# A hybrid encoder trunk on one core: a new order of work at the entry of the state-mixing layer, and products moved from GpSimd to VectorE

### What does this kernel compute?

```python
xm = h[:, :, None, :] + xx[:, :, None, :] * mu
xr, xw, xk, xv, xa, xg = [xm[:, :, i] for i in range(6)]
r = xr @ w_rkv[0]
k = xk @ w_rkv[1]
v = xv @ w_rkv[2]
w_log = -jax.nn.softplus(-(w0 + jnp.tanh(xw @ w1) @ w2)) - 0.5
decay = jnp.exp(-jnp.exp(w_log.astype(F32)))
a = jax.nn.sigmoid(a0 + (xa @ a1) @ a2)
g = jax.nn.sigmoid(xg @ g1) @ g2
kk = hs(k * k_k).astype(F32)
kk = kk / jnp.maximum(jnp.sqrt(jnp.sum(kk * kk, axis=-1, keepdims=True)), 1e-12)
k = k * (1 + (a - 1) * k_a)
...
bonus = jnp.sum(hs(r) * hs(k) * r_k, axis=-1, keepdims=True) * hs(v)
```

### Which lines change?

GpSimd no longer multiplies in this layer: the four products (`A` by the inverse decays, `K` by the gain, `K` by the inverse decays, `R` by the decays) are on VectorE, three of them over four tiles in one instruction, as are the factors' product and the decays on them. The gate's mix (into `VV` now, not `K`) comes behind the first mix, and its low-rank product behind the first main product; six low-rank rows come ahead of the first product, and the others are dealt out behind products 1, 2 and 3. ScalarE loads the table of Tanh early through a one-column activation. Slab 5 is split ahead of the third mix, slab 6 within it. Fillers, fans and bonus sums stand at other products. The waits follow the new order.

```diff
--- before.py
+++ after.py
@@ -489,6 +490,12 @@
         cqn_done, lat_parts, kc_rope, latf_done, head_roped = map(sem, "cqn_done lat_parts kc_rope latf_done head_roped".split())
 
 
+
+        ROWS_AFTER = {-1: [(m, a) for m in range(3) for a in range(2)],
+                      1: [(m, a) for m in (3, 4) for a in range(2)] + [(m, 2) for m in range(3)],
+                      2: [(m, a) for m in (5, 6) for a in range(2)] + [(m, 2) for m in (3, 4)],
+                      3: [(7, a) for a in range(2)] + [(m, 2) for m in (5, 6, 7)]}
+        ROW_AT = {row: z + 1 for z, row in enumerate(row for i in (-1, 1, 2, 3) for row in ROWS_AFTER[i])}
 
         CHUNKS = 5
         PREP = ("J0", "J1", "J2", "J3", "T0", "T1", "vt0", "vt1")
@@ -758,16 +765,6 @@
                     store(o_[name][0, 0].rearrange("(k q) -> k q", q=128), shot[8 * z:8 * z + 8, :])
 
                 state = i_["state_b_wkv"][0, 0].rearrange("(q e) i j -> e i q j", e=2)
-                for m in range(KD):
-                    pool.wait_ge(gain_done, m + 1)
-                    pool.tensor_tensor(A[:, m, :], A[:, m, :], XX[:, m, :], ALU.mult)
-                    pool.wait_ge(kk_used, m + 1)
-                    chain(pool.tensor_tensor(K[:, m, :], K[:, m, :], sq[:, m % 2, :], ALU.mult))
-                    pool.tensor_tensor(K[:, m, :], K[:, m, :], XX[:, m, :], ALU.mult)
-                    pool.wait_ge(rkv_evac, KD + m + 1)
-                    if m == 0:
-                        pool.wait_ge(decay_done, 1)
-                    pool.tensor_tensor(R[:, m, :], R[:, m, :], HN[:, m, :], ALU.mult).then_inc(keys_done, 1)
                 pool.wait_ge(keys_done, KD)
                 for e in range(2):
                     pool.dma_start(SSi[64 * e:64 * e + 64, :, :], state[e]).then_inc(state_in, 16)
@@ -1343,28 +1340,34 @@
                 for z in range(2):
                     tiles = range(4 * z, 4 * z + 4)
                     for k in tiles:
-                        pe.wait_ge(lora_mix, 9 * z + k % 4 + 1)
+                        pe.wait_ge(lora_mix, 5 * z + k % 4 + 1)
                         low_rank(4, L1, narrow, HN, k, opens=k == 0)
-                    pe.wait_ge(lora_mix, 9 * z + 5)
+                    pe.wait_ge(lora_mix, 5 * z + 5)
                     for k in tiles:
                         low_rank(4, L1X, narrow, XX, k, closes=k == KD - 1)
-                    for k in tiles:
-                        pe.wait_ge(lora_mix, 9 * z + 6 + k % 4)
-                        low_rank(6, L1, wide, K, k, opens=k == 0, closes=k == KD - 1)
                 pe.wait_ge(shift_set, 1)
-                pe.transpose(psum[3][0:16, 0:128], sho[:, :], ident).then_inc(shift_turned, 1)
-
-                def lora_rows(m):
-                    if m == 0:
-                        pe.wait_ge(shift_out, 1)
-                        pe.wait_ge(lora_in, 96)
-                        pe.wait_ge(lora_act, 3)
-                    if m >= 2:
-                        pe.wait_ge(lora_evac, 3 * m - 3)
-                    for a in range(3):
+                pe.transpose(psum[1][0:16, 0:128], sho[:, :], ident).then_inc(shift_turned, 1)
+                keep(4, 7)
+
+                def wide_low_rank():
+                    for k in range(KD):
+                        pe.wait_ge(lora_mix, 11 + k)
+                        low_rank(4, L1, wide, VV, k, opens=k == 0, closes=k == KD - 1)
+
+                def low_rank_rows(i):
+                    for m, a in ROWS_AFTER[i]:
+                        if i < 0 and m == 0 and a == 0:
+                            pe.wait_ge(lora_in, 96)
+                            pe.wait_ge(lora_act, 2)
+                        if m == 0 and a == 2:
+                            pe.wait_ge(lora_act, 3)
+                        if m >= 2:
+                            pe.wait_ge(lora_evac, ROW_AT[m - 2, a])
                         r_ = (slice(0, 64), slice(64, 128), slice(0, 128))[a]
                         pe.matmul(psum[(2, 5)[m % 2] + a][:, 0:T], L2[r_, int(a == 2), 128 * m:128 * m + 128], (LTg if a == 2 else LT)[r_, :],
                                   start=True, stop=True).then_inc(lora_out, 1)
+
+                low_rank_rows(-1)
 
                 def key_sums(m):
                     if m == 0:
@@ -1387,35 +1390,36 @@
                     pe.matmul(psum[6 + m % 2][:, 0:T], C("headsum"), xn[:, m % 2, :], start=True, stop=True).then_inc(hs_done, 1)
 
                 sums_at = {5: (0, 1), 6: (2, 3), 7: (4, 5), 8: (6, 7)}
-                fans_at = {12: (0, 1), 13: (2, 3, 4), 14: (5, 6, 7)}
-                bonus_at = {18: (0,), 19: (1,), 20: (2,), 22: (3, 4), 23: (5, 6, 7)}
+                fans_at = {13: (0, 1), 14: (2, 3, 4), 15: (5, 6, 7)}
+                bonus_at = {20: (0, 1), 23: (2, 3, 4, 5, 6, 7)}
                 for i in range(24):
                     n, j = s0 + i // 2, i // 8
-                    if i == 10:
-                        keep(8, 6)
                     ready(n)
                     if i >= 2:
                         pe.wait_ge(rkv_evac, i - 1)
+                    if i == 1:
+                        pe.wait_ge(shift_out, 1)
                     xh, xl = ((XH, XL), (XH2, XL2), (XH, XL))[j]
 
                     def mixed(k):
-                        if i == 0:
-                            keep(2 if k else 6, 7)
+                        if i == 0 and k > 4:
+                            keep(2, 7)
                         pe.wait_ge(mix_done, KD * j + k + 1)
 
                     product(psum[i % 2][:, 0:T], n, 128 * (i % 2), lambda k: xh[:, k, :], lambda k: xl[:, k, :],
                             before=mixed if i % 8 == 0 else None)
-                    if i < 4:
-                        lora_rows(2 * i)
-                        lora_rows(2 * i + 1)
+                    if i == 0:
+                        wide_low_rank()
+                    elif i < 4:
+                        low_rank_rows(i)
                     for m in sums_at.get(i, ()):
                         key_sums(m)
                     for m in fans_at.get(i, ()):
                         keep({2: 2, 4: 1, 7: 6}.get(m, 0), 6)
                         key_fans(m)
                     for m in bonus_at.get(i, ()):
-                        if m in (4, 7):
-                            keep(8 if m == 7 else 3, 2)
+                        if m == 2:
+                            keep(8, 2)
                         bonus_sums(m)
 
                 HALF = (slice(0, 64), slice(64, 128))
@@ -2078,6 +2082,8 @@
                 s0 = first_slab[layer, "mix"]
                 done = done_after[s0 - 1]
                 split_hi(s0 + 1)
+                act.wait_ge(still_set, 1)
+                act.activation(spare[:, :], still[:, 0:1], ACT.Tanh)
 
                 def high(j, k):
                     act.wait_ge(mix_raw, KD * j + k + 1)
@@ -2090,17 +2096,16 @@
                 def middle(a):
                     r_ = (slice(0, 64), slice(64, 128), slice(0, 128))[a]
                     act.wait_ge(lora_mid, 1 + a // 2)
-                    act.activation((LTg if a == 2 else LT)[r_, :], psum[4 + a // 2 * 2][r_, 0:T], (ACT.Tanh, ACT.Copy, ACT.Sigmoid)[a]
+                    act.activation((LTg if a == 2 else LT)[r_, :], psum[4][r_, 0:T], (ACT.Tanh, ACT.Copy, ACT.Sigmoid)[a]
                                    ).then_inc(lora_act, 1)
 
-                def lora_rows(m):
-                    for a in range(3):
-                        act.wait_ge(lora_out, 3 * m + a + 1)
-                        ps = psum[(2, 5)[m % 2] + a][:, 0:T]
-                        if a < 2:
-                            act.activation((LW, A)[a][:, m, :], ps, ACT.Sigmoid, bias=vcol(("b_w0", "b_a0")[a], m)).then_inc(lora_evac, 1)
-                        else:
-                            act.copy(G[:, m, :], ps).then_inc(lora_evac, 1)
+                def low_rank_row(m, a):
+                    act.wait_ge(lora_out, ROW_AT[m, a])
+                    ps = psum[(2, 5)[m % 2] + a][:, 0:T]
+                    if a < 2:
+                        act.activation((LW, A)[a][:, m, :], ps, ACT.Sigmoid, bias=vcol(("b_w0", "b_a0")[a], m)).then_inc(lora_evac, 1)
+                    else:
+                        act.copy(G[:, m, :], ps).then_inc(lora_evac, 1)
 
                 def tile(i):
                     act.wait_ge(mm_done, done + i + 1)
@@ -2118,27 +2123,38 @@
 
                 def key_gain(m):
                     if m >= 2:
-                        act.wait_ge(keys_done, m - 1)
+                        act.wait_ge(gain_used, m - 1)
                     act.activation(sq[:, m % 2, :], A[:, m, :], ACT.Identity, scale=vcol("b_k_a", m), bias=onemka[:, m:m + 1]).then_inc(gain_done, 1)
 
                 def gate_scale(m):
                     act.wait_ge(bonus_out, m + 1)
                     act.activation(G[:, m, :], G[:, m, :], ACT.Copy, scale=vcol("b_ln_w", m)).then_inc(gate_done, 1)
 
+                highs(0, 0, 2)
                 middle(0)
-                high(0, 0)
                 middle(1)
```

(125 more changed lines are left out.)

### What does the profiler show before the change?

How to read it: one execution, slowest core, us unless ns; L and a number is a source line. 1 busy time by engine, 2 the same in 40 slices (tenths; PEclk the granted TensorE clock), 3 DMA queues, 4 the chain that set the end, 5 groups by cost and what they waited for, 6 DMA issues and landing times.

```text
span 1653.2 us, 36557 instructions
## 1 busy us (share of the span) xinstructions
PE 1609.4 (97%) x13805; PEld 1537.0 (93%) x13805; DVE 1137.8 (69%) x1989; ACT 841.4 (51%) x1593; POOL 711.1 (43%) x695
## 2 busy tenths in 40 slices
PE   8989999999999999999999999999999999999998
PEld 8879999997898999999999877999999878999997
DVE  6967777537587567777755766777765796777743
ACT  5465555534653333555543474566533464655533
POOL 5644666200065211466611351466611764566500
PEclk9999999999999999999999999999999999999999
DMA  5415556453230004555455321555445513555443
GB/s 188 163 52 147 149 145 166 137 149 104 82 123 8 11 4 135 153 146 144 138 147 172 118 80 51 151 152 152 136 140 159 154 53 102 153 146 145 133 143 105
DMA packets 331820, 203.97 MB, mean 123 GB/s; under 512 B 7816, under 2 KB 327448, under 8 KB 331584
## 3 DMA queue, kind: packets, MB, share of 16 engines
q1 hardware_dynamic: 329200, 195.45, 41.0%
q0 software_dynamic: 1776, 5.60, 1.0%
q10 hardware_dynamic: 736, 1.41, 0.2%
HBM read 198.95 MB, written 3.39 MB: 122 GB/s over the span
## 4 chain that ended last, share of the span: by engine, by line
PE 79%; DVE 8%; POOL 5%; ACT 4%; issue 3%; DMA 1%; SPq 0%; DVEq 0%; POOLq 0%; ACTq 0%
PE bank L980 22%; PE bank L982 22%; PE bank L981 22%; PE bank L1438 4%; DVE lo L2349 2%; ACT hi L1785 2%; POOL lo L688 1%; PE bank L992 1%; PE bank L1366 1%; DVE SC L2566 1%; POOL qsin L708 1%; PE bank L1337 1%; PE bank L1034 1%; POOL K L766 1%; PE bank L966 1%
## 5 line engine op out<-in xcount | busy, mean ns | idle before, releaser
L980 PE MATMUL bank<-XH,hi 128*128 128x320 f32 (+1 forms) x1912 | 599.0, 313 | 2.6 <-issue 1.2
L2349 DVE TENSOR_TENSOR lo<-raw,hi 128x2048 fp32r<-128x2048 f32 (+2 forms) x193 | 408.3, 2116 | 271.1 <-ACT hi L1785 271.1
L982 PE MATMUL bank<-XH,lo 128*128 128x320 f32 (+1 forms) x1912 | 590.7, 309 | 0.0
L981 PE MATMUL bank<-XL,hi 128*128 128x320 f32 (+1 forms) x1912 | 590.7, 309 | 0.0
L1785 ACT ACTIVATE hi<-raw 128x2048 fp32r<-128x2048 f32 (+2 forms) x201 | 352.1, 1752 | 74.1 <-PE bank L982 65.4
L980 PEld LDWEIGHTS bank<-XH,hi 128*128 128x128 f32 (+1 forms) x1912 | 358.7, 188 | 12.6 <-issue 7.2
L981 PEld LDWEIGHTS bank<-XL,hi 128*128 128x128 f32 (+1 forms) x1912 | 358.8, 188 | 1.3
L982 PEld LDWEIGHTS bank<-XH,lo 128*128 128x128 f32 (+1 forms) x1912 | 358.7, 188 | 0.0
L737 POOL TENSOR_TENSOR upad<-upad,rpad 128x656 f32<-128x656 f32 x88 | 147.7, 1678 | 204.3 <-ACT upad L1906 204.3
L980 PE MATMUL bank<-GH,hi 128*128 128x320 f32 x704 | 218.6, 311 | 1.8 <-DVE lo L2349 1.8
L741 POOL COPY ust<-upad 128x4 f32 (+1 forms) x176 | 214.1, 1247 | 13.5 <-POOL upad L737 13.0
(11 more groups left out here) (396 smaller groups left out, 2317.0 us busy)
## 6 DMA issues: line engine op xcount, KB each, us to landing
raw<-in_f_w_up SPq DMA_DIRECT2D x176, 512.0 KB, 5.0
raw<-in_f_w_down SPq DMA_DIRECT2D x64, 704.0 KB, 4.7
raw<-in_b_w_rkv SPq DMA_DIRECT2D x12, 1024.0 KB, 5.1
raw<-in_a_w_in SPq DMA_DIRECT2D x11, 1024.0 KB, 5.6
raw<-in_a_w_out SPq DMA_DIRECT2D x8, 1024.0 KB, 5.2
raw<-in_b_w_out SPq DMA_DIRECT2D x4, 1024.0 KB, 6.1
raw<-in_c_w_out SPq DMA_DIRECT2D x4, 1024.0 KB, 5.2
raw<-in_a_w_in SPq DMA_DIRECT2D x6, 512.0 KB, 4.5
```

The source lines that it names most:

```text
L980: pe.matmul(out, a, xh(k), start=(start and k == 0), stop=False)
L981: pe.matmul(out, a, xl(k), start=False, stop=False)
L982: last = pe.matmul(out, b, xh(k), start=False, stop=(stop and k == kt - 1))
L2349: dve.tensor_tensor(lo[n % 2][:, 0:w_], raw[n % 2][:, 0:w_], hi[n % 2][:, 0:w_].bitcast(F32), ALU.subtract).then_inc(w_lo, 1)
```

### How fast was the old version?

| what | us |
|---|---|
| median of three runs | 1652.77 |
| the profiled execution, its own time | 1655.15 |
| span of its trace | 1653.2 |
| TensorE busy over the span | 1609.4 |
| stretch of the mixer, first normed scale to the recurrence's first matmuls | 379.76 to 519.63 |
| VectorE busy from 379.7 to 540, of 160.3 | 115.84 |
| GpSimd busy from 470 to 500, of 30 | 29.29 |
| VectorE: the gate's mix into `K`, eight ops | 3.9 |
| VectorE: decays on the factors and bonus rows (L2702, L2704, L2710), 24 ops | 16.7 |

### What did the forecast say?

The prediction took the change to act where TensorE streams the 24 products of the three mixes. It summed 4 us at the entry and 3 from GpSimd's chain, less 2 at the tail, to 5 us won: 1648 us, range 1641 to 1655.

### Did it help?

The edit hardly moved the run time (+0.48%).

The kernel became slower: 1662.0 us (median of 5 runs) against 1655.2 us for before in the same comparison, a ratio of 1.0048 (95% interval 1.0036 to 1.0059). All of it arises in the changed layer, as the traces show when their times are counted from the same point in both, the first normed scale of the mixer (379.76 us before, 379.32 after). Behind the opening of the recurrence the kernels are the same; that stretch took 1131.3 to 1135.8 us in the eleven profiles of this case, so that the opening shows the change better than a profile's whole time.

The account below looks back on a forecast made before the run.

Parts of the forecast that it names:

- the entry: First mix and first product: mixing starts about 4.4 us earlier, low-rank rows replace fillers; 3 to 5 us won, summed as 4.
- GpSimd's chain: GpSimd's products, 470.23 to 499.27, for which VectorE's key work waits; moving them to VectorE wins 3 us.
- the tail: Behind the last product: six bonus sums trail at VectorE's pace, about 1.6 us each, where three did; 2 us given back.
- This wait: Ahead of product 14: TensorE will wait, as VectorE has some 24 us of work between products 7 and 14.
- VectorE's load: VectorE taking GpSimd's products: about level, 15.8 us against 7.3, with about as much got back in decay and bonus-row ops.
- 0.48 us for an undisturbed multiply: VectorE's multiply over 320 columns: 0.48 us undisturbed, 0.92 us beside GpSimd.
- The rival in the prediction: VectorE, alone on the path, brings weight remainders of slabs 9 to 11 late, bonus tail adds: 1657 us; slower given 0.15.

Follow-up runs that it names:

- the late part of the change alone: Kernel before, with VectorE making GpSimd's products and the change's fans, bonus sums (six behind the last product) and late VectorE order: 1661.7 us, ratio 1.0043.
- The late part with four sums in the tail: Kernel before, with GpSimd's products on VectorE and the change's late order, but four bonus sums behind the last product: 1656.4 us, ratio 0.9996.
- The entry alone: Changed kernel with GpSimd's products, VectorE's late order, fans and bonus sums put back as before: 1657.3 us, ratio 1.0012.
- the sums spread: Changed kernel with four bonus sums behind the last product in place of six, VectorE's rows made earlier, fewer tail fillers: 1658.4 us, ratio 1.0017.

### Why was the prediction wrong?

The prediction was 1648 us, faster, from 4 us won at the entry of the layer, 3 us won by taking GpSimd's chain of products (29 us long) away, and 2 us given back by more bonus sums at the end. The kernel took 1662.0 us, against 1655.2 before. Points in time below are counted from the layer's first normed scale; the layer's 24 large products are numbered 0 to 23.

The main cause of the measured outcome is the tail. Six bonus sums stand behind the last of the 24 products, where three stood, and the later ones each have to wait for VectorE to use an earlier sum and make the next row. From the end of the last product to the recurrence the kernel needs 9.9 us in place of 4.1. That is 5.8 of the 6.7 us by which the recurrence opens later (146.5 in place of 139.8), while the last product itself ends only 0.9 us later. With four sums there in place of six, and VectorE's rows made earlier to suit, the late part of the change, on the entry of before, took 0.9996 of the time of before (0.9985 to 1.0008), against 1.0043 with six; the whole change took 1.0017 with four, against 1.0048.

The miss is larger than the loss, 5 us forecast as won against 6.7 lost. By the end of the last product 7 us were to be won, and 0.9 were lost: the two gains failed, and they make 7.9 us of the miss; the size of the tail makes the other 3.8. The terms one by one:

- The tail was foreseen in kind: six sums at about 1.6 us each where three stood. Its turn was sized well (1.45 us measured), but the sum put 2 us on it. Three more turns are 4.8 us at its own price, no row gives the 2 us, and 5.8 were measured. In the tail the clock fell to 0.50, so that the last two sums and the first two steps of the recurrence (1.90 and 1.60 us in place of 1.08 and 0.93) ran slower; with fillers that held the clock at 1.00 the tail still took 9.4 us.
- That 3 us come from GpSimd's chain was wrong. It stood in the chain of waits, but TensorE was streaming beside it all the while, so that the last product did not end much sooner without it: it ended at 135.7 us before, and at 134.8 with the late part of the change alone, which has three bonus sums fewer ahead of it. The late part with four sums in the tail also does without the chain, and it won nothing (0.9996). The profile before told so: TensorE was busy 29.9 of the 30 us from 470 to 500 in the trace's own time, only 2.1 of them with fillers.
- That the entry wins 4 us was wrong. VectorE's first mix does begin 3.7 us earlier, but the gate's mix only moved behind it: VectorE's scans (the running sums of the decays, much further on) end at 87.5 us in place of 87.3. TensorE gains for a while, product 4 starts 1.0 us earlier and product 13 2.8, for the gate's low-rank product moved from a wait onto the path. All of it is given back ahead of product 14, where TensorE waits 3.5 us for ScalarE, which has the evacuation of product 12 queued behind an Exp that waits for these scans. This wait had been foreseen, but the sum has no term for it. The clock falls behind it, product 14 takes 5.3 us in place of 3.8, and it ends at 96.3 us in place of 96.2. The entry alone, with the late part of before, took 1.0012 (1.0001 to 1.0023).
- That VectorE's load stays level was right: from the remainder of slab 7 to the last bonus product it worked 47.5 us before and 45.6 after. The Trainium skill, "GPSIMD Engine Reference", section "Specifications", says that GpSimd shares its SBUF interfaces with VectorE and contends with instructions that have two SBUF inputs; the traces agree, with 1.15 to 1.22 us for a 320-column multiply of two SBUF inputs beside GpSimd and 0.48 without it. The prediction read its 0.48 us for an undisturbed multiply from one that takes an operand from PSUM and took as long beside GpSimd; that it fits the others too is luck.
- The rival in the prediction, late weight remainders with the tail on top, for 1657 us, had the right side and put the smaller thing first: TensorE waits 1.0 us for remainders in all of the stretch.

Why the entry alone costs 2 us and is not neutral is shown by one trace and no experiment. There TensorE runs out of work 2.2 us ahead of a small matmul (the third fan) that waits for VectorE, its clock falls to the lower level, and product 14 ends 3.3 us later than before; the recurrence opens 2.2 us later. The entry alone with fillers in this gap was not run. In three of the eight profiles with the new entry the granted clock is down in the first product too (0.79 from 395 to 403 us in the trace's time with the sums spread, 1.00 in the profile of the change), which puts all that follows 1.5 us later. The entry has fewer fillers, but putting them back there was not tried.

### What carries over to other kernels?

Look at what stands behind the last long matmul: small matmuls that take turns with another engine cost a whole turn each there (1.45 us here), and little between long products, where the other engine is ahead (two of them took 0.8 us in all between products 20 and 21 here). An engine in the chain of waits is worth removing only if the engine that sets the end idles for it; if that one streams throughout, removal moves the wait. A new order of the same work on an engine does not bring what stands behind all of it any sooner (here VectorE's scans, at 87.5 us in place of 87.3). When waits are filled and the time stays, count what the setting engine still has to do in order.

### What did the runs show of the hardware?

TensorE's clock is not fixed by the kernel's order of work alone. The two kernels with the late part on the entry of before are the same up to product 14 and idle alike ahead of it (1.37 and 1.39 us), and yet the clock held in one profile and fell in the other, where product 14 took 5.3 us in place of 3.8 (470 to 474 us, first with six sums at the end, then with four):

```profile
470.00:474.00 4.00, 2.63 (x17) 1.96 (x17) 2.37 (x3) 3.97 (x4) 0.00 (x0) 1.00 0.35 110
```

```profile
470.00:474.00 4.00, 2.61 (x12) 2.13 (x11) 1.66 (x3) 3.97 (x5) 0.00 (x0) 0.76 0.51 159
```

The key heads (VectorE's normed keys) end 1.5 us later in the second. The Trainium skill, "TensorE: Matmul & The Clock Gate", section "What's actually happening", names two levels, 1.2 and 2.4 GHz, and says that the point at which the clock rises after a start varies from run to run. The traces agree on the levels, with 0.50 and 1.00; the variation that these two profiles show is of a fall behind a short gap in the middle of a kernel, of which that sentence does not speak. A gap of 1.4 us is thus a risk in this kernel and not a fixed price. Part of the spread between executions (1653.3 to 1659.5 us for the second kernel, whose profile is of the slowest) may come from it, which was not measured.
